# Router logits in two column halves of TensorE, added and turned by one product with a constant

**Profiler page.** How to read it: one execution, slowest core, us unless ns; L and a number is a source line. 1 busy time by engine, 2 the same in 40 slices (tenths; PEclk the granted TensorE clock), 3 DMA queues, 4 the chain that set the end, 5 groups by cost and what they waited for, 6 DMA issues and landing times.

```text
span 1323.3 us, 16196 instructions
## 1 busy us (share of the span) xinstructions
PE 1107.0 (84%) x6619; PEld 658.2 (50%) x6619; DVE 420.4 (32%) x663; ACT 293.4 (22%) x452; POOL 56.8 (4%) x68
## 2 busy tenths in 40 slices
PE   8999999999999888679877966977797697679666
PEld 7888888878884334235323422532352253235223
DVE  6646687775443323003011200310131030013102
ACT  7445566584430100000000000000000000000000
POOL 3000011401100000000000000000000000000000
PEclk9999999999999798879688877886887898788779
DMA  9956454636658999999999999999999999999995
GB/s 320 292 186 190 156 164 157 225 127 231 254 215 365 428 428 427 428 428 427 428 429 428 428 429 428 429 428 428 428 428 428 429 430 428 428 428 429 428 428 234
DMA packets 95656, 471.49 MB, mean 356 GB/s; under 512 B 8466, under 2 KB 69504, under 8 KB 70528
## 3 DMA queue, kind: packets, MB, share of 16 engines
q1 hardware_dynamic: 95616, 470.94, 87.9%
HBM read 468.83 MB, written 2.10 MB: 356 GB/s over the span
## 4 chain that ended last, share of the span: by engine, by line
PE 57%; DMA 37%; DVE 2%; issue 2%; ACT 1%; POOL 1%; DVEq 0%; ACTq 0%
DMA ring<-in_w_up 37%; PE banks L1358 16%; PE banks L1575 8%; PE banks L1360 8%; PE banks L1607 6%; PE banks L1590 5%; PE banks L1526 5%; PE banks L1539 4%; PE banks L1300 2%; PE banks L1379 1%; POOL h_tok L462 1%; DVE y_exp L1261 1%; PE banks L1411 0%; DMA x_acc<-in_x 0%; PE banks L1483 0%
## 5 line engine op out<-in xcount | busy, mean ns | idle before, releaser
L1575 PE MATMUL banks<-ring,x_exp 128*32 128x512 f32 x2048 | 283.7, 692 | 145.3 <-DMA ring<-in_w_up 93.4
L1575 PEld LDWEIGHTS banks<-ring,x_exp 128*32 128x32 f32 x2048 | 62.1, 118 | 348.9 <-DMA ring<-in_w_up 135.9
L1358 PE MATMUL banks<-hT,w_split 128*128 128x512 f32 x576 | 204.1, 399 | 0.0
L1607 PE MATMUL banks<-ring,hidT 128*32 128x512 f32 x1024 | 171.5, 831 | 17.1 <-DVE hidT L1255 17.1
L892 DVE TENSOR_TENSOR w_split<-ring,w_split 128x1024 fp32r<-128x1024 f32 x116 | 146.7, 1283 | 116.0 <-ACT w_split L583 115.6
L1360 PE MATMUL banks<-hT,w_split 128*128 128x256 f32 x576 | 161.0, 280 | 0.0
L583 ACT ACTIVATE w_split<-ring 128x1024 fp32r<-128x1024 f32 x116 | 121.7, 1060 | 125.2 <-PE banks L1360 125.2
L1250 DVE COPY up_sb<-banks 128x512 f32<-128x512 f32 x32 | 22.1, 691 | 361.6 <-PE banks L1575 361.6
L1358 PEld LDWEIGHTS banks<-hT,w_split 128*128 128x128 f32 x576 | 108.2, 188 | 25.8 <-issue 0.2
L1360 PEld LDWEIGHTS banks<-hT,w_split 128*128 128x128 f32 x576 | 108.6, 189 | 0.2
L1261 DVE COPY y_exp<-banks 32x512 f32<-32x512 f32 x64 | 44.2, 691 | 184.6 <-PE banks L1607 184.1
(11 more groups left out here) (234 smaller groups left out, 897.4 us busy)
## 6 DMA issues: line engine op xcount, KB each, us to landing
ring<-in_w_gate SPq DMA_DIRECT2D x64, 2048.0 KB, 31.5
ring<-in_w_up SPq DMA_DIRECT2D x64, 2048.0 KB, 34.4
ring<-in_w_down SPq DMA_DIRECT2D x64, 2048.0 KB, 35.7
ring<-in_w_in SPq DMA_DIRECT2D x20, 2048.0 KB, 9.1
ring<-in_w_out SPq DMA_DIRECT2D x8, 2048.0 KB, 8.2
x_acc<-in_x SPq DMA_DIRECT2D x4, 1024.0 KB, 8.6
ring<-in_w_in SPq DMA_DIRECT2D x4, 512.0 KB, 8.9
out<-x_acc SPq DMA_DIRECT2D x8, 256.0 KB, 2.8
```

The lines of the kernel that those rows point to most:

```text
L1358: pe.matmul(dst[:, 0:2 * PW], stationary[:, 0, cols], moving.rearrange("p s n -> p (s n)"), start=(k == 0 and cc == 0), stop=False)
L1575: ins = pe.matmul(dst[SLOTS * j:SLOTS * (j + 1), :], x_exp[:, c, cols], weights[:, cc * F:(cc + 1) * F], start=(c < 4), stop=(c >= KC - 4))
L1607: ins = pe.matmul(b_down[SLOTS * n:SLOTS * (n + 1), :], hidT[:, f, :], weights[:, ff * D + n * DB:ff * D + (n + 1) * DB], start=(f == 0), ...
```

**Starting point.**

| what | value |
|---|---|
| median of three runs | 1325.27 us |
| the profiled execution's own time | 1325.09 us |
| its span in the profile | 1323.3 us |
| TensorE matmuls busy | 1107.0 us (84%) |
| weight loads busy | 658.2 us (50%) |
| VectorE busy | 420.4 us (32%) |
| ScalarE busy | 293.4 us (22%) |

**Reference program.**

```python
x = x + y @ w_out[l]                       # 256 tokens x 2048
h2 = rmsnorm(x, norm_ffn[l])
# hierarchical_moe(h2, ...), xt = h2 as (256, 2048)
grp_logits = (xt @ w_rg) + b_rg            # 4 groups
exp_logits = ((xt @ w_re) + b_re).reshape(t, N_GROUPS, EXPERTS_PER_GROUP)   # 32 experts
# top group, top 2 experts in it, gates; then for each expert
hid = jax.nn.silu(xb @ w_gate[e]) * (xb @ w_up[e])
return hid @ w_down[e]
```

**Change tried.** Of the two chunks of a step, the first goes to columns 0 to 63 of the array and rows 0 to 63 of the PSUM tile, the second to columns 64 to 127 and rows 64 to 127; each half has its own sum over eight chunks. The stationary operand is 64 columns wide: 36 of the chunk and 28 of what follows in SBUF, which no one reads. After the last step all 128 rows are copied, and a product with a constant (ones at rows g and 64 + g of column g) adds the two halves and turns them in one. The constant is made by GpSimd at the start.

```diff
@@ -150,8 +150,12 @@
         o += 12 * SEQ * 4
         ident = at("ident", [P], F32, o)
         ones = at("ones", [P], F32, o + 512)
-        w_rt = at("w_rt", [KC, NG + NE], F32, o + 1024)
-        o += 1024 + KC * (NG + NE) * 4
+        NR = NG + NE
+        HALF = P // 2
+        w_rt_all = at("w_rt", [(KC - 1) * NR + HALF], F32, o + 1024)
+        w_rt = w_rt_all[:, 0:KC * NR].rearrange("p (c g) -> p c g", c=KC)
+        fold_halves = at("fold_halves", [NR], F32, o + 1024 + KC * NR * 4 + P)
+        o += 1024 + KC * NR * 4 + P + 160
         before = at("before", [P], BF16, o)
         ones_b = at("ones_b", [P], BF16, o + 256)
         fold = at("fold", [SLOTS], F32, o + 512)
@@ -430,6 +434,8 @@
 
             pool.memset(ident[:, :], 0.0)
             pool.memset(fold[:, :], 0.0)
+            pool.memset(fold_halves[:, :], 0.0)
+            pool.memset(w_rt_all[:, KC * NR:], 0.0)
             pool.memset(c_eps[:, :], EPS)
             pool.memset(prm_rows[:, :], 0.0).then_inc(consts_ready, 1)
             pool.memset(ones[:, :], 1.0)
@@ -446,7 +452,12 @@
                               allow_small_or_imprecise_dtypes=True))
             pool.affine_select(out=ident[:, :], in_=ident[:, :], compare_op=ALU.not_equal, fill=1.0,
                                base=0, pattern=[[-1, P]], channel_multiplier=1)
+            pool.affine_select(out=fold_halves[:, :], in_=fold_halves[:, :], compare_op=ALU.not_equal, fill=1.0,
+                               base=0, pattern=[[-1, NR]], channel_multiplier=1)
             for j in range(P // SLOTS):
+                if j == 1:
+                    pool.affine_select(out=fold_halves[:, :], in_=fold_halves[:, :], compare_op=ALU.not_equal, fill=1.0,
+                                       base=-HALF, pattern=[[-1, NR]], channel_multiplier=1)
                 pool.affine_select(out=fold[:, :], in_=fold[:, :], compare_op=ALU.not_equal, fill=1.0,
                                    base=-SLOTS * j, pattern=[[-1, SLOTS]], channel_multiplier=1)
                 if j + 1 < P // SLOTS:
@@ -1057,7 +1068,7 @@
             token_rstd(2)
 
             dve.wait_ge(logitsT_full, 1)
-            dve.tensor_copy(logitsT[0:NG + NE, :], bank[AUX + 2][0:NG + NE, 0:SEQ]).then_inc(logitsT_ready, 1)
+            dve.tensor_copy(logitsT[:, :], bank[AUX + 2][:, 0:SEQ]).then_inc(logitsT_ready, 1)
 
 
             TT = TILES
@@ -1460,7 +1471,6 @@
                 sums(U_YA + j, proj[:, BLK_XA + 2 * j:BLK_XA + 2 * j + 2, :])
             piece(20, 0, "w")
 
-            NR = NG + NE
             logits_bank = bank[AUX + 2]
 
             def transpose_x2(k):
@@ -1480,8 +1490,9 @@
 
                 pe.wait_ge(x2T_ready, k + 1)
                 for c in range(2):
-                    ins = pe.matmul(logits_bank[0:NR, 0:SEQ], w_rt[:, 2 * k + c, :], x2T[:, k % 2, c, :],
-                                    start=(k == 0 and c == 0), stop=(k == N_OUT - 1 and c == 1))
+                    first = (2 * k + c) * NR
+                    ins = pe.matmul(logits_bank[HALF * c:HALF * (c + 1), 0:SEQ], w_rt_all[:, first:first + HALF],
+                                    x2T[:, k % 2, c, :], start=(k == 0), stop=(k == N_OUT - 1))
                 ins.then_inc(x2T_used if k < N_OUT - 1 else logitsT_full, 1)
 
             pe.wait_ge(router_in, ROUTER_PARS)
@@ -1496,8 +1507,8 @@
             logits(N_OUT - 1)
             pe.wait_ge(logitsT_ready, 1)
             for t in range(TILES):
-                ins = pe.transpose(bank[AUX + 3][:, t * NR:(t + 1) * NR], logitsT[0:NR, t * P:(t + 1) * P],
-                                   ident[0:NR, 0:NR])
+                ins = pe.matmul(bank[AUX + 3][:, t * NR:(t + 1) * NR], logitsT[:, t * P:(t + 1) * P],
+                                fold_halves[:, :], start=True, stop=True)
             ins.then_inc(logits_full, 1)
             keep_clock(bank[0], 20)
```

**Predicted.** TensorE sets the pace up to the routing, then the expert weights stream at a flat 428 GB/s. Five steps save 2.15 us, less 0.3 us added at the end: 1.85 us net, giving 1323.4 us, range 1321.6 to 1325.6.

**After the run.** The kernel needs nearly the same time, 0.19% less.

Over 20 runs of each kernel the median went from 1325.86 to 1323.66 us, 2.2 us less. The ratio is 0.9981 with a 95% interval of 0.9973 to 0.9989, which is 1.5 to 3.6 us off 1325.86 (the two medians alone give 0.9983). The interval leaves out 1, so the change makes the kernel faster, by about 0.2%; whether it is more or less than 0.2% stays open. The forecast was 1323.4 us.

A forecast was written before the change was run, and what follows sets the result against it.

The forecast's parts named there:

- What one step saves: Router's products for one output projection step: two halves bring 0.98 to about 0.55 us, 0.43 us less per step.
- How many steps count: Router steps on TensorE's chain: five of eight count, 5 x 0.43 = 2.15 us; the last three steps' saving is hidden behind VectorE.
- What is added at the end: Two turns after the router steps (0.31 us) become true products, 0.45 or 0.98 us; 0.3 us more taken.
- What was to cost nothing: Copy over 128 partitions instead of 36 costs the same; extra GpSimd constants end before its first real work is released.
- That it reaches the end: Time saved on TensorE's chain before the first expert product reaches the end in full, since TensorE frees the stream's ring places.
- the sum: Whole kernel: 2.15 us saved by five router steps less 0.3 us added at the end, net 1.85 us.
- The other side: Router steps and end product: four instructions too few to overlap, wider weights save nothing, end product 0.67 us more: 1326.0 us.

**Why the prediction was right, and where a term was off.**

**Main cause.** The kernel is faster because the two chunks of a router step, sent to the two column halves of the array, are multiplied at the same time. A step on TensorE's chain fell from 0.98 to 0.58 us, and five of the eight steps lie on that chain: 2.0 us, the largest part of the 2.76 us by which the experts start earlier. With both chunks put back into one half, the wider weights and the end product kept, the step took 1.01 us and the kernel 1325.32 us beside 1325.39 for the kernel before. With each step's products issued four times, the halves gave 1331.94 us and the one half 1346.55: an instruction of 256 columns costs 0.108 us in halves and 0.216 in one. The start times in the traces say the same: in halves two instructions, one of each half, start 0.005 to 0.007 us apart, and the next two follow 0.21 us or more behind; in one half each instruction starts about 0.216 us or more behind the one before. The Trainium skill, page TensorEngine Tiling (Array Packing), section Theoretical Speedup, gives up to a factor of 2 where the small dimension is at most 64; the trace agrees, 0.216 / 0.108 = 2.0. Each half of the columns writes rows of PSUM of its own, so the runs don't tell the columns of the array from the rows of PSUM that go with them.

**What one step saves.** Forecast: 0.43 us, from 0.98 to 0.55, by the pace of the experts' products in four column groups. Measured: 0.40. The halves alone bring the whole 0.43, from 1.01 us in one half to 0.58; the wider weights, which the forecast had at nothing, cost 0.03 (0.98 us with 36 columns, 1.01 with 64). A step is four instructions, 4 x 0.108 or 4 x 0.216 us, and a fixed 0.15 us, the same in halves (0.58 - 0.43) and in one half (1.01 - 0.86). The Trainium skill, page TensorEngine Tiling (Array Packing), section Key Properties, says that a change of the tiling mode drains TensorE; no run here parts such a drain from the rest of the 0.15 us.

**How many steps count.** Forecast: five of eight, since the sixth lies in the shadow of VectorE's last residual and the last two end just as VectorE comes out of its chain for the norm. Right: from the last residual to the copy of the logits it takes 4.27 us, before the change 4.28, though each of these steps became 0.4 us shorter too. With four copies of each product in halves these steps showed at once: VectorE waited 1.69 us for TensorE before the copy.

**What is added at the end.** Forecast: 0.3 us for two products in place of two turns. Measured: 0.64 us in place of 0.31, of which 0.24 reached the gather; with this part alone changed, 0.63 us and 0.31 at the gather. A plain fp32 product is two instructions, a turn one, and that is where it comes from: 36 rows or 128 made no difference. Nothing behind it takes the delay in, as the products without use and VectorE's routing both start after it. The gather itself starts when TensorE's products without use end and not when VectorE is done: with this part alone changed, VectorE's selection was ready 0.6 us before the gather. In the changed kernel the first 40 of these products took 4.54 us in place of 4.66, and so 0.24 us arrived instead of 0.31.

**What was to cost nothing.** The extra constants delay TensorE's first products without use at the start of the kernel from 4.35 to 4.80 us, but the first turns of the input only from 10.87 to 10.90 and GpSimd's first real work from 8.41 to 8.44. The copy of 128 partitions takes 0.42 us as that of 36.

**That it reaches the end.** Right: the first experts' products start 2.76 us earlier, the first long wait for weights 2.75 us earlier, and the runs are 2.2 us shorter in the median, with 1.5 to 3.6 us as the interval.

**What the sum lacked.** Its terms as measured give 5 x 0.40 - 0.24 = 1.76 us; forecast were 1.85. The traces show 2.65 - 0.24 = 2.41 us between the first step and the gather. The 0.65 us between is in the five projection pieces behind these steps: before the change one of them took 11.3 us and four 11.5, after it four took 11.3 and one 11.5, though their instructions are the same. A second trace of each kernel gave the same five. So the step that failed is a silent one: that the pieces between the router steps stay as long as they were. What sets a piece's pace stays open, and so whether these 0.65 us belong to the change; the interval of the runs holds 1.76 as well as 2.41. A further 0.35 us of the 2.76 lies ahead of the first step and isn't explained either.

**How near the forecast came.** That 1323.4 us lies 0.3 us from the median of 1323.66 is in part luck. The forecast set out from 1325.27 us, the median of three runs, where 20 runs gave 1325.86; the start 0.6 us too low and the gain 0.35 us too small (1.85 of 2.2) pull in opposite directions. What the traces bear out is the sum's own working: 1.76 us measured for 1.85.

**The other side.** The rival was that four instructions are too few to overlap, which would have ended at 1326.0 us. It didn't come: in a step of four instructions the halves save the same 0.43 us as in each further copy (0.86 - 0.43), since the fixed part is the same either way.

**What to carry to other kernels.**

Where two small products with at most 64 output rows run one after the other, give them the two column halves of the array and look in the trace for half the time per instruction; the sum of the halves can ride in a product that follows anyway, at the price of a product in place of a turn. Before counting the gain, go through the steps one by one and strike out those that end while another engine still holds what comes next: here three of eight gave nothing. Look also at what the next stage waits for: here it was products without use, with VectorE done 0.6 us before. To show a gain that is close to the spread of the runs, multiply its cause (here four copies) and check that the time follows; and compare the parts that weren't changed, since they can move by as much.

**What the runs showed of the hardware.**

A piece is 32 pairs of fp32r products (128x512 and 128x256, weights of 128 columns). It keeps one of two paces throughout: from the first pair's start to the last's 350 or 357 ns a pair on average (347 or 353 without the first, longer spacing), at a granted clock of 1.00 (2.4 GHz) in both and with no idle time of TensorE. Of the five pieces behind a router step one is fast before the change, four after it, each the same in a second trace; none with the halves undone, one with four copies in halves, none with four copies in one half. With only the end product changed, which runs behind all of them, it is the second piece that is fast and not the first. The piece ahead of the first step took 11.29 us in one trace of the changed kernel and 11.10 in the other, 353 and 347 ns a pair. So the pace isn't set by the length of the step alone, and what sets it stays open. At 0.22 us a piece that is up to 1.1 us over five pieces, as much as a small change is worth, and it can be mistaken for the change's own effect.

Weight loads of 64 columns take 0.136 us each in the run with four copies in halves, more than the 0.108 us at which the products follow one another there; 16 of them, 2.18 us in sum, lie within 1.49 us. So the loads of the two halves run beside each other and beside the products. In one half too, with four copies, a load of 0.137 us lies within the 0.216 us from one product to the next.
